# Attention with stacked key parts, two rounded score products, and the first two tiles' projections gathered together

### What does this kernel compute?

```python
xn = rms_norm(h, mix_norm_g)
proj = xn @ w_in                       # 1024 columns to Q, K, V (512 each) and the rest
qah = rms_norm(split_heads(qa, A_HEADS), qn_a)
kah = rms_norm(split_heads(ka, A_HEADS), kn_a)
...
scores = jnp.einsum('bhcqd,bhckd->bhcqk', qc, kb).astype(jnp.float32) * (dh ** -0.5)
...
scores = scores + bias[None, :, None]
scores = jnp.where(valid[None, None, :, None, :], scores, NEG_INF)
probs = jax.nn.softmax(scores, axis=-1).astype(v.dtype)
out = jnp.einsum('bhcqk,bhckd->bhcqd', probs, vb)
```

### What does the change do?

K and Q are normed into an array that holds each head twice side by side, so that the transpose of a head has it in both halves of the partitions. Q's is kept in a rounded part and a rest, both in both halves; K's has its rounded part in the lower half and its rest in the upper. A head's scores are then two rounded products over 128 partitions. The transposes of Q and of K are each done in two fills of four heads. x is held in two buffers of parts. The projections of tiles 0 and 1 are gathered at once in six PSUM banks, block by block as the weights come; a tile's Q and V are no longer filled in two pieces, and scores(n+2) stands ahead of the fill. The raw weights have 8 places, in the place of the rests.

```diff
-        self.raw = sbuf(c.nc, st, f"{name}_raw", [P, slots, width]) if raw is None else raw
         self.h = sbuf(c.nc, st, f"{name}_wh", [P, KD, width], F32R)
+        place = c.nc.sbuf_base
         self.l = sbuf(c.nc, st, f"{name}_wl", [P, KD, width], F32R)
+        if raw is None:
+
+            assert slots == KD
+            raw = c.nc.alloc_sbuf_tensor_at(f"{name}_raw", [P, KD, width], F32, offset=place)
+        self.raw = raw
...
-        kT, V = t_("kt", [P, NP, KEEP * P]), t_("v", [P, KEEP, AW])
+        kS, V = t_("ks", [P, AH, KEEP * P], F32R), t_("v", [P, KEEP, AW])
         bias, ext, rev = t_("bias", [P, AH, 2 * P]), t_("ext", [AH, EXT]), t_("rev", [AH, REL])
         xb, xT = t_("x", [P, D]), t_("xt", [P, KD * P])
-        xTh, xTl = t_("xth", [P, KD * P], F32R), t_("xtl", [P, KD * P], F32R)
-        qT = t_("qt", [P, 2, NP, P])
-        qk, qkn, sq = t_("qk", [P, 2, AW]), t_("qkn", [P, 2, AW]), t_("sq", [P, AW])
+        xTh, xTl = t_("xth", [P, 2, KD * P], F32R), t_("xtl", [P, 2, KD * P], F32R)
+        qH, qL = t_("qh", [P, AH, P], F32R), t_("ql", [P, AH, P], F32R)
+        qk, qkn, sq = t_("qk", [P, 2, AW]), t_("qkn", [P, 2, AH, 2, HD]), t_("sq", [P, AW])
         junk = t_("junk", [P, D], BF16)
+        place_p = nc.sbuf_base
         Pr, PTs = t_("p", [P, 2, WIN * P]), t_("pt", [P, 2, WIN * P])
+        xT1 = nc.alloc_sbuf_tensor_at("a_xt1", [P, KD * P], F32, offset=place_p)
...
-        Q, K, V_, QT, KT = range(5)
-        pj = Filled(c, "a_pj", 5, [KT], [Q, K, V_, QT])
+        Q, K, QT0, V_, KT0, QT1, KT1 = range(7)
+        QTS, KTS = (QT0, QT1), (KT0, KT1)
+        EARLY = 2
+        pj = Filled(c, "a_pj", 7, [QT0, KT0, QT1, KT1], early=([QT0, QT1, KT0, KT1], [QT0, KT0, QT1, KT1]))
+        p_full, p_hi = c.sem("a_p_full"), c.sem("a_p_hi")
+        BANKS = ((c.bank[1], c.bank[0], c.bank2[2][:, 0:512]), (c.bank2[0][:, 0:512], c.bank2[1][:, 0:512], c.bank2[2][:, 512:1024]))
+        TAKEN = [(0, Q), (0, K), (0, V_), (1, V_), (1, Q), (1, K)]
...
-        PIECES = [(Q, 0), (Q, 1), K, (V_, 0), (V_, 1), QT, KT]
+        PIECES = [Q, K, QT0, V_, KT0, QT1, KT1, None]
...
             load_turned(0)
+            W.load(sp, [0])
+            load_turned(1)
+            W.load(sp, [1])
             sp.dma_start(ident[:], d["ident"]).then_inc(const_in, 16)
-            W.load(sp, [0])
             for half in range(2):
                 sp.dma_start(gq[64 * half:64 * half + 64, :], d["qn_a"].rearrange("(p a) -> p a", a=1)).then_inc(const_in, 16)
                 sp.dma_start(gk[64 * half:64 * half + 64, :], d["kn_a"].rearrange("(p a) -> p a", a=1)).then_inc(const_in, 16)
-            W.load(sp, [1])
+            W.load(sp, range(2, 4))
             load_rows(0)
             sp.dma_start(rev[:], d["rel_bias"]).then_inc(rev_in, 16)
-            W.load(sp, range(2, KD))
+            W.load(sp, range(4, KD))
...
             def split_x(t):
-                act.wait_ge(xt_in, 16 * (t + 1))
-                if t:
-                    act.wait_ge(xt_lo, t)
-                    pj.wait_full(act, t - 1, V_)
-                act.activation(xTh[:], xT[:], ACT.Copy).then_inc(xt_hi, 1)
+                act.wait_ge(xt_in[t % 2], 16 * (t // 2 + 1))
+                if EARLY <= t < 2 * EARLY:
+                    act.wait_ge(p_full, 3 * (t - EARLY) + 3)
+                elif t >= EARLY:
+                    pj.wait_full(act, t - EARLY, V_)
+                act.activation(xTh[:, t % 2, :], source(t)[:], ACT.Copy).then_inc(xt_hi, 1)
+
+            def take_early(t, f):
+                act.wait_ge(p_full, 3 * t + (Q, K, V_).index(f) + 1)
+                act.wait_ge(rx_done, t + 1)
+                bank = BANKS[t][(Q, K, V_).index(f)]
+                if f == V_:
+                    i = act.activation(V[:, t, :], bank[:], ACT.Copy, scale=rx[:, t:t + 1])
+                else:
+                    if t:
+                        act.wait_ge(qkn_done, f + 1)
+                    i = act.activation(qk[:, f, :], bank[:], ACT.Copy, scale=rx[:, t:t + 1])
+                i.then_inc(p_hi, 1)
...
+                elif f in QTS:
+                    i = act.activation(qH[:, group(f), :], tiles(PJ[:]), ACT.Copy, scale=gq8[:])
                 else:
-                    i = act.activation(qT[:, t % 2], tiles(PJ[:]), ACT.Copy, scale=gq8[:])
+                    at = (t % KEEP) * P
+                    i = act.activation(kS[:, group(f), at:at + P], tiles(PJ[:]), ACT.Copy, scale=gk[:])
...
-            split_x(0)
+            for t in range(EARLY):
+                split_x(t)
             for k in range(KD):
                 W.split_hi(act, k)
-                if k == 2:
+                if k == 5:
                     sum_squares(0)
+            sum_squares(1)
+            for t, f in TAKEN[:4]:
+                take_early(t, f)
             act.wait_ge(gq8_set, 1)
-            for f in range(Q, KT):
-                take(0, f)
-            split_x(1)
-            sum_squares(1)
+            take_early(1, Q)
+            take(0, QT0)
+            take(0, QT1)
+            take_early(1, K)
+            take(0, KT0)
+            take(0, KT1)
             exps(0)
+            exps(1)
             for t in range(NT):
                 for h in range(AH):
                     n = t * AH + h
                     turned(n)
-                    if n + 1 < N:
-                        exps(n + 1)
-                    for tile, f in whole(t, h):
+                    short = [p for p in pieces(t, h) if p[1] in QTS + KTS]
+                    for tile, f in short:
                         take(tile, f)
-                    if h == AH - 2 and t + 2 < NT:
+                    if n + 2 < N:
+                        exps(n + 2)
+                    if h == 1 and t + 2 < NT:
                         split_x(t + 2)
-                    if h == AH - 1 and t + 2 < NT:
+                    if h == 3 and t + 2 < NT:
                         sum_squares(t + 2)
+                    if not short:
+                        for tile, f in pieces(t, h):
+                            take(tile, f)
...
-                    pe.wait_ge(qkn_done, 2 * t + f - QT + 1)
-                    for p in range(NP):
-                        mm = pe.transpose(PJ[:, p * P:(p + 1) * P], qkn[:, f - QT, p * P:(p + 1) * P], ident[:])
-                if part != 0:
-                    mm.then_inc(pj.full, 1)
+                    i = int(f in KTS)
+                    pe.wait_ge(qkn_done, 2 * t + i + 1)
+                    for p, h in enumerate(range(AH)[group(f)]):
+                        twice = qkn[:, i, h].rearrange("p s e -> p (s e)")
+                        mm = pe.transpose(PJ[:, p * P:(p + 1) * P], twice, ident[:])
+                mm.then_inc(pj.full, 1)
...
                 for slot, at, length in runs(t):
-                    mm = pe.matmul(S[n % 2][:, at * P:(at + length) * P], qT[r, t % 2, p, :],
-                                   kT[r, p, slot * P:(slot + length) * P], start=True, stop=True)
+                    out, keys = S[n % 2][:, at * P:(at + length) * P], kS[:, h, slot * P:(slot + length) * P]
+                    pe.matmul(out, qH[:, h, :], keys, start=True, stop=False, skip_group_check=True)
+                    mm = pe.matmul(out, qL[:, h, :], keys, start=False, stop=True, skip_group_check=True)
...
+            for k in range(KD):
+                pe.wait_ge(W.lo, k + 1)
+                for t in range(EARLY):
+                    if k == 0:
+                        pe.wait_ge(xt_lo, t + 1)
+                    for j in range(3):
+                        cols = slice(j * AW, (j + 1) * AW)
+                        mm = product(pe, BANKS[t][j][:], (xTh[:, t, k * P:(k + 1) * P], xTl[:, t, k * P:(k + 1) * P]),
+                                     (W.h[:, k, cols], W.l[:, k, cols]), k == 0, k == KD - 1)
+                        if k == KD - 1:
+                            mm.then_inc(p_full, 1)
             pe.wait_ge(const_in, CONSTS)
-            for f in range(5):
+            for f in pj.order(0):
                 fill(0, f)
             scores(0)
             scores(1)
                 for h in range(AH):
                     n = t * AH + h
                     turn(n)
+                    if n + 2 < N:
+                        scores(n + 2)
                     for tile, f in pieces(t, h):
                         fill(tile, f)
                     if n:
                         values(n - 1)
-                    if n + 2 < N:
-                        scores(n + 2)
             values(N - 1)
...
-                if f == KT:
-                    pj.wait_full(dve, t, f)
-                    dve.tensor_scalar(kT[:, :, slot * P:(slot + 1) * P], tiles(PJ[:]), gk[:], None, ALU.mult).then_inc(pj.lo, 1)
+                at = (t % KEEP) * P
+                if f in QTS:
+                    pj.wait_hi(dve, t, f)
+                    dve.scalar_tensor_tensor(qL[:, group(f), :], tiles(PJ[:]), gq8[:], qH[:, group(f), :].bitcast(F32),
```

(144 more changed lines are left out.)

2 lines of the change are left out of this document (1 added, 1 removed).

### What does the profiler show before the change?

How to read it: one execution, slowest core, us unless ns; L and a number is a source line. 1 busy time by engine, 2 the same in 40 slices (tenths; PEclk the granted TensorE clock), 3 DMA queues, 4 the chain that set the end, 5 groups by cost and what they waited for, 6 DMA issues and landing times.

```text
span 1401.0 us, 17989 instructions
## 1 busy us (share of the span) xinstructions
PE 1230.1 (88%) x6136; PEld 1007.5 (72%) x6136; DVE 847.2 (60%) x1064; ACT 709.3 (51%) x816; POOL 351.8 (25%) x374
## 2 busy tenths in 40 slices
PE   4899999997489999759992899999999999999993
PEld 2677777776368888648881788887777777777772
DVE  4233334433634544345556688888888888888871
ACT  4233444434543333222222677777777777777761
POOL 0221111110122424111122133333323333323320
PEclk9899999999689999769995899999999999999997
DMA  6211111001732211135633699999999999999971
GB/s 227 75 38 38 38 39 38 1 8 33 282 100 68 91 53 48 36 116 210 220 142 137 213 366 370 373 366 358 364 365 355 349 359 363 358 366 358 357 261 37
DMA packets 60945, 279.32 MB, mean 199 GB/s; under 512 B 15184, under 2 KB 16992, under 8 KB 36320
## 3 DMA queue, kind: packets, MB, share of 16 engines
q1 hardware_dynamic: 51168, 261.85, 50.0%
q0 software_dynamic: 9728, 16.82, 4.8%
HBM read 265.75 MB, written 29.65 MB: 211 GB/s over the span
## 4 chain that ended last, share of the span: by engine, by line
DMA 24%; PE 18%; DVE 7%; issue 4%; ACT 2%; POOL 0%; SPq 0%; DVEq 0%; POOLq 0%; ACTq 0%
DMA weights_raw<-w_gate_dram 22%; PE pair L98 5%; PE pair L99 5%; PE pair L100 5%; DVE expert_l L1613 4%; DVE e_xtl L1829 2%; ACT e_xth L1728 2%; PE pair L1352 1%; PE bank L1387 1%; DMA e_xg<-hn_dram,e_ix 1%; PE pair L1774 1%; ACT expert_h L1609 0%; DMA e_ident<-ident_dram 0%; POOL row_dram L1285 0%; PE bank L1781 0%
## 5 line engine op out<-in xcount | busy, mean ns | idle before, releaser
L1613 DVE TENSOR_TENSOR expert_l<-weights_raw,expert_h 128x2048 fp32r<-128x2048 f32 x192 | 428.9, 2284 | 24.3 <-ACT expert_h L1609 24.1
L1609 ACT ACTIVATE expert_h<-weights_raw 128x2048 fp32r<-128x2048 f32 x192 | 365.8, 1914 | 126.6 <-DMA weights_raw<-w_gate_dram 76.8
L98 PE MATMUL pair<-expert_h,e_xth 128*128 128x512 f32 x512 | 206.9, 404 | 24.7 <-DVE e_xtl L1829 24.7
L99 PE MATMUL pair<-expert_l,e_xth 128*128 128x512 f32 x512 | 202.1, 395 | 0.0
L100 PE MATMUL pair<-expert_h,e_xtl 128*128 128x512 f32 x512 | 201.5, 394 | 0.0
L98 PEld LDWEIGHTS pair<-expert_h,e_xth 128*128 128x128 f32 x512 | 97.4, 190 | 53.8 <-issue 29.0
L1704 POOL DMA_INDIRECT out_dram<-e_y,e_ix_y x32 | 96.6, 3019 | 144.6 <-ACT e_y L1738 144.6
L100 PEld LDWEIGHTS pair<-expert_h,e_xtl 128*128 128x128 f32 x512 | 97.0, 189 | 22.1
L99 PEld LDWEIGHTS pair<-expert_l,e_xth 128*128 128x128 f32 x512 | 97.1, 190 | 18.5
L98 PE MATMUL pair<-expert_h,e_hth 128*128 128x512 f32 x256 | 103.2, 403 | 7.7 <-DVE e_htl L1833 7.7
L98 PE MATMUL bank<-a_wh,a_xth 128*128 128x512 f32 x192 | 85.1, 443 | 20.9 <-DVE a_wl L183 19.2
(11 more groups left out here) (269 smaller groups left out, 2272.3 us busy)
## 6 DMA issues: line engine op xcount, KB each, us to landing
weights_raw<-w_gate_dram SPq DMA_DIRECT2D x64, 1024.0 KB, 12.6
weights_raw<-w_up_dram SPq DMA_DIRECT2D x64, 1024.0 KB, 12.9
weights_raw<-w_down_dram SPq DMA_DIRECT2D x64, 1024.0 KB, 13.0
a_raw<-w_in_dram SPq DMA_DIRECT2D x8, 768.0 KB, 6.4
weights_raw<-w_in_dram SPq DMA_DIRECT2D x8, 640.0 KB, 5.3
a_xt<-x_turned_dram SPq DMA_DIRECT2D x8, 512.0 KB, 3.9
a_x<-x_dram SPq DMA_DIRECT2D x8, 512.0 KB, 4.7
b_xt<-x_turned_dram SPq DMA_DIRECT2D x8, 512.0 KB, 3.6
```

The costliest lines, as they stand in the source:

```text
L98: pe.matmul(out, ah, bh, start=first, stop=False, skip_group_check=True)
L99: pe.matmul(out, ah, bl, start=False, stop=False, skip_group_check=True)
L1609: act.activation(self.part(self.h, j), self.part(self.raw, j), ACT.Copy).then_inc(self.hi[j], 1)
L1613: eng.tensor_tensor(self.part(self.l, j), self.part(self.raw, j), self.part(self.h, j).bitcast(F32), ALU.subtract).then_inc(self.lo[j], 1)
```

### What were the times without the change?

| | |
|---|---|
| median of three (lowest, highest) | 1404.08 us (1400.36, 1407.16) |
| the profiled execution, its span | 1402.76 us, 1401.0 us |
| granted clock of TensorE, mean of the span | 0.938 |
| TensorE busy over the span | 1230.1 us, 88% |
| VectorE, ScalarE, GpSimd busy | 847.2, 709.3, 351.8 us |
| attention stage, start to its last store | 0 to 342.64 us |
| TensorE, VectorE, ScalarE busy in 152 to 186 us | 33.91, 10.98, 13.03 us |
| TensorE busy in 0 to 20, 20 to 40, 40 to 60, 60 to 80 us | 4.36, 15.49, 14.81, 19.23 us |
| granted clock in the same four | 1.00, 0.83, 0.83, 1.00 |

### What was expected?

The prediction took TensorE to bound the attention part: 20 us less from scores, 9 less from the start, 7 more from transposes, so 22 us less, 1382 us, range 1368 to 1398.

### Did it help?

Faster: a run takes 1.7% less time than it did.

The changed kernel takes 1379.34 us (median of 4, 1375.28 to 1381.85) against 1403.75 us (median of 4, 1400.36 to 1407.16) of the kernel before: a ratio of 0.9834, 95% interval 0.9811 to 0.9857. That is 24.4 us less by the medians, and the attention stage has all of it: the last tile's output is computed at 318.67 us instead of 341.92 us, 23.25 us earlier, and the spans of the two profiled executions differ by 21.8 us (1379.2 and 1401.0 us).

The account below looks back on a forecast made before the run.

Parts of the forecast that it names:

- That TensorE bounds the stage and its savings go to the end: Attention stage: TensorE's matmuls leave little idle time, so time saved there comes straight off the stage's end; later stages untouched.
- Scores, 20 us: Attention heads' scores: two rounded products replace a float32 one, 22 us less in late heads, about 8 in early, weighed to 20.
- Transposes, 7 us: Transposes of Q and K on TensorE: eight more in each of seven tiles cost about 7 us.
- Start, 9 us less: Attention's start: gathering tiles 0 and 1 together has both tiles' Q, K, V at 54 us, saving 9 of 22 us.
- The way to the slower side, 1414 us: Attention: narrow pieces four times slower, scores save nothing, transposes and split cost 7 us each, start loses 3; slower chance 0.04.

### Why was the forecast right, and how two of its terms missed?

**Main cause.** The kernel is faster because each head's scores are two rounded products over 128 partitions instead of one float32 product over 64. With float32 scores put back and nothing else altered, the changed kernel took 1411.65 us instead of 1379.34 us, slower than the 1402.09 us of the original beside it. By the time at which the attention stage computes its last output (341.92 us before, 318.67 us after), the ledger is:

| part | how measured (time of that last output) | us |
|---|---|---|
| rounded score products | put back to float32: 350.78 us | -32.1 |
| 64 added transposes | all 128 done twice: 332.69 us, half of the difference | +7.0 |
| joint gather of tiles 0 and 1 | undone: 319.68 us | -1.0 |
| remainder (evictions of Q and K in two steps, order of the scores, x buffers) | worked out from the others, not run by itself | +2.9 |
| sum | 318.67 - 341.92 | -23.25 |

Each time in it is of one execution, and four or five executions of one of these kernels lay 1.4 to 7.3 us apart. So the two small rows, -1.0 and +2.9 us, are not clear of noise. By the medians of whole kernels the scores are 32.3 us, all transposes twice 12.6 us and the joint gather 1.0 us.

The forecast was 1382 us, with 20 us less from scores, 7 us more from transposes and 9 us less from the start. The total came within 3 us by luck, because two misses cancelled: the scores gave 12 us more than their term, and the start, with all else that is neither scores nor transposes, cost 1.9 us where 9 us were to be gained, 11 us less than its term.

**That TensorE bounds the stage and its savings go to the end:** right. It was busy for 33.91 of 34 us in mid-stage (152 to 186 us) before, and the 32.1 us of the scores came out of it. The later stages kept their length within 1.5 us (1059.1 us from that output to the end of the span before, 1060.5 us after).

**Scores, 20 us:** mis-sized; it measured 32.1 us. The forecast worked out 22 us for late heads and 8 us for early ones, together close to what came, then cut the sum to 20 us, since no row showed a rounded product of 128 columns and such pieces might run four times slower. They do not. Four of them in a row, 512 columns together, took 0.40 us where one product of 512 columns takes 0.23 us: 1.7 times the wide ones' time, not four times. The loss to narrow pieces is made up by what the estimate left out: a head of tile 7 went from 3.10 to 2.42 us, of which only 0.44 us are the products and the rest is shorter distances to their neighbours.

**Transposes, 7 us:** right. Doing all 128 of them twice added 14.0 us, 0.11 us for each against the 0.12 us of the forecast, so by that measure the 64 that the change added are 7.0 us.

**Start, 9 us less:** this step failed. It held that V of tile 1 would be ready more than 20 us earlier, at 54 us, and that 9 us of this would be left after the chain behind it. V of tile 1 was evicted at 50.49 us, better than thought, yet tile 1's first copy of transposed probabilities came at 91.00 us instead of 83.78 us. With the joint gather undone the kernel took 1380.37 us: the gather itself is worth 1 us.

The forecast had the gather end later than it did, as it misread a row. It took 0.28 us for a product from the 24 products of V in the original, and in that figure is a wait for the bank's eviction. TensorE before, the first two and the last of the 24:

```profile
41.22 0.50 PE L98 MATMUL bank<-a_wh,a_xth 128*128 128x512 f32 x1 [0.78 <-ACT a_qk L341]
41.56 0.40 PE L99 MATMUL bank<-a_wl,a_xth 128*128 128x512 f32 x1
...
46.69 0.40 PE L100 MATMUL bank<-a_wh,a_xtl 128*128 128x512 f32 x1
```

Without that wait they stand 0.24 us apart. The 144 products of the joint gather start from 14.04 to 50.06 us, 0.25 us apart on average, and none waits for an eviction.

What came behind the gather lost more than was allowed for. The runs show three things in that step's place.

First, the gather ends for both tiles at once, so nothing stands over the chain of the norms. Timeline after, once the last product has started:

```profile
50.06 0.40 PE L100 MATMUL pair<-a_wh,a_xtl 128*128 128x512 f32 x1
...
51.57 2.06 DVE L580 TENSOR_TENSOR a_qkn<-a_qk,a_rh 128x1024 f32<-128x1024 f32 x1 [2.05 <-POOL a_rh L349]
...
53.77 1.05 PE L474 MATMUL bank<-a_ident,a_qkn 128*128 128x128 f32 x4 [3.32 <-DVE a_qkn L580]
...
59.04 1.12 PE L474 MATMUL bank<-a_ident,a_qkn 128*128 128x128 f32 x4 [4.22 <-DVE a_ql L559]
```

TensorE waits 3.3 us for Q's norm, then 4.2 us for the rest of Q's first half, which VectorE takes only after K's norm, as its program has it in that order. With tile 0's blocks gathered ahead of tile 1's, and nothing else altered, the kernel took 1372.73 us, and the first exponential came at 62.28 us instead of 68.38 us, tile 1's first copy at 84.91 us instead of 91.00 us.

Second, TensorE's granted clock fell to 0.50, its 1.2 GHz level, over 55 to 89 us, after the engine had gone from full to half idle (16.39 of 34 us busy). With 120 products that nothing reads put in its waits the stretch read 1.00, the 2.4 GHz level, tile 1's first copy came at 87.55 us, 3.4 us earlier, and the kernel took 1375.99 us instead of 1379.34 us. The Trainium skill, in "TensorE: Matmul & The Clock Gate", section "What's actually happening", states that idleness puts the array at half clock and that activity releases it; the trace agrees, 0.50 against 1.00 in the same stretch. The forecast had no term for this.

Third, the stacked parts lengthen the chain. Each half of Q and K is evicted rounded by ScalarE and then as a rest by VectorE, and the next transposes wait for both. Even without the joint gather tile 0's first exponential came 6.8 us later than in the original (59.89 and 53.10 us). From tile 0's first transposes to its first score it was 7.9 us (47.50 to 55.39 us) against 2.9 us (47.86 to 50.79 us), 5.0 of the 6.8 us. No run went without the stacked parts alone, so this one is read from rows. The forecast counted the transposes themselves and no part of this.

**The way to the slower side, 1414 us:** it did not come about. Its two conditions were narrow pieces four times slower, which took 1.7 times as long, and a start that loses 3 us with its chain, which did happen, and more (7.2 us at tile 1's first copy).

### What carries over to other kernels?

Where a float32 product of short contraction leaves half of the array's partitions empty, put the two parts of one operand there: two rounded products then do the work of one float32 product in less time (0.84 us against 1.28 us for 640 columns here), and the gain is real where TensorE is the bound. Work moved ahead to fill idle time was also cover for something; ask what stands over the chain afterwards, and finish first the part that the chain waits for. When a forecast has opposed terms, measure each by itself, since a right total can hold two wrong ones.

### What did the runs show of the hardware?

- At full clock a rounded product of 512 columns, each with its own weight load, stands 0.23 us from the next. One of 128 columns stands 0.06 us from the next when it comes right behind a wide one, and 0.11 us in a row of narrow ones, twice its columns' share.
- In a head of tile 7, turning the score from float32 to rounded saved 0.24 us outside the products: transposes to scores went from 0.65 to 0.47 us, and the products with V behind them, up to the next transposes, from 1.17 to 1.11 us.
- VectorE's norm of 128x1024 elements took 2.06 us at 51.57 us, with GpSimd's square of 1.03 us running beside it from 51.51 us, and 1.23 us where GpSimd did nothing:

```profile
51.51 1.03 POOL L345 TENSOR_TENSOR a_sq<-a_qk 128x512 f32<-128x512 f32 x1
...
103.01 1.23 DVE L580 TENSOR_TENSOR a_qkn<-a_qk,a_rh 128x1024 f32<-128x1024 f32 x1 [2.04 <-POOL a_rh L349]
```

  The difference, 0.83 us, is on the chain twice at the start, for Q and for K. With tile 0's blocks gathered ahead of tile 1's, GpSimd's square for tile 1 started only near the end of K's norm, and that norm too took 1.23 us instead of 2.05 us:

```profile
50.62 1.23 DVE L581 TENSOR_TENSOR a_qkn<-a_qk,a_rh 128x1024 f32<-128x1024 f32 x1 [2.05 <-POOL a_rh L349]
...
51.73 1.04 POOL L345 TENSOR_TENSOR a_sq<-a_qk 128x512 f32<-128x512 f32 x1 [1.14 <-ACT a_qk L384]
```

  The Trainium skill, in "SBUF — State Buffer", section "Who interferes with whom", states that a VectorE instruction with two SBUF inputs contends with a GpSimd instruction that reads SBUF; the traces agree, 2.06 and 2.05 us beside the square and 1.23 us without it.
